# Transformer layers on eight cores: context tokens first in the input projection, LayerNorm head in three pieces, fillers moved

**Profiler page.** One profiled execution on the slowest core, in us unless ns is written; L12 is line 12 of the kernel. 1 busy time (PEld: TensorE's weight loads), 2 busy tenths in 40 slices (PEclk: granted clock), 3 DMA queues, 4 the chain that ended last, 5 costly groups with the idle time before them and its releaser, 6 DMA issues.

```text
span 3292.9 us, 36010 instructions; the slowest of 8 cores (3254.5 to 3292.9 us)
## 1 busy us (share of the span) xinstructions
PE 2598.9 (79%) x12033; PEld 1078.0 (33%) x12033; DVE 1876.0 (57%) x2386; ACT 1329.7 (40%) x1777; POOL 198.5 (6%) x234
## 2 busy tenths in 40 slices
PE   2679768898777868899767876889877795888975
PEld 2331224343232223344323222434323222333422
DVE  0444457637566547736656645763756644774664
ACT  1335444304534644313452644430453454441345
POOL 1100001001000000001100000100100000000000
PEclk9785889999888979999889888989988897999988
DMA  9832027546113014646411203654611300333201
GB/s 162 119 52 32 1 36 93 71 64 76 23 29 45 0 24 60 85 57 90 47 29 13 33 1 43 86 71 64 76 23 29 45 1 12 40 40 44 39 1 77
DMA packets 243451, 159.17 MB, mean 48 GB/s; under 512 B 39624, under 2 KB 239816, under 8 KB 243272
## 3 DMA queue, kind: packets, MB, share of 16 engines
q0 software_dynamic: 231264, 139.25, 32.5%
q1 hardware_dynamic: 12008, 17.63, 1.7%
HBM read 287.70 MB, written 8.39 MB: 90 GB/s over the span
## 4 chain that ended last, share of the span: by engine, by line
PE 43%; DVE 28%; issue 13%; ACT 13%; DMA 2%; DVEq 1%; ACTq 0%; SPq 0%
PE ps L167 43%; DVE U L167 17%; DVE xT L167 7%; ACT U L167 7%; ACT ysq L167 2%; ACT hT L167 1%; DVE lnq L167 1%; DVE hT L167 1%; DMA U<-vecpack 1%; DVE lnm L167 1%; ACT lnq L167 1%; ACT ybf L167 1%; DMA U<-x_in 1%; DVEq L162 1%; ACT xT L167 1%
## 5 line engine op out<-in xcount | busy, mean ns | idle before, releaser
L167 PE MATMUL ps<-hT,ring 128*128 128x512 bf16 x5472 | 1299.3, 396 | 270.9 <-DVE U L167 115.7
L167 PEld LDWEIGHTS ps<-hT,ring 128*128 128x128 bf16 x5472 | 543.9, 101 | 988.0 <-issue 426.9
L167 DVE SCALAR_TENSOR_TENSOR U<-ps,vecs,U 128x510 f32<-128x510 f32 (+1 forms) x704 | 699.6, 1013 | 93.8 <-ACT U L167 54.5
L167 PE MATMUL ps<-U,ring 128*128 128x512 bf16 x2496 | 627.4, 406 | 73.0 <-DVE U L167 42.4
L167 ACT ACTIVATE U<-ps,vecs 128x1024 f32<-128x1024 f32 (+3 forms) x384 | 356.9, 972 | 418.4 <-PE ps L167 418.4
L167 DVE SCALAR_TENSOR_TENSOR xT<-ps,coef,xT 128x512 f32<-128x512 f32 (+1 forms) x256 | 208.8, 816 | 477.2 <-PE ps L167 476.9
L167 DVE TENSOR_TENSOR U<-U 128x512 bf16<-128x512 f32 (+8 forms) x296 | 274.7, 928 | 275.9 <-ACT U L167 266.8
L167 ACT ACTIVATE U<-U 128x512 f32<-128x512 f32 (+1 forms) x176 | 148.4, 843 | 641.3 <-DVE U L167 641.3
L167 PEld LDWEIGHTS ps<-U,ring 128*128 128x128 bf16 x2496 | 256.6, 103 | 400.1 <-issue 153.4
L167 PE MATMUL ps<-U 128*128 128x512 bf16 (+1 forms) x736 | 270.3, 464 | 21.0 <-ACT U L167 20.5
L167 ACT ACTIVATE U<-ps 128x1024 bf16<-128x1024 f32 (+1 forms) x208 | 188.3, 919 | 122.6 <-PE ps L167 119.1
(11 more groups left out here) (66 smaller groups left out, 1249.4 us busy)
## 6 DMA issues: line engine op xcount, KB each, us to landing
ring<-w_mod POOLq DMA_DIRECT2D x48, 1024.0 KB, 10.2
ring<-w_up POOLq DMA_DIRECT2D x88, 512.0 KB, 6.5
ring<-w_down POOLq DMA_DIRECT2D x16, 896.0 KB, 9.6
ring<-w_down POOLq DMA_DIRECT2D x8, 1024.0 KB, 8.4
U<-x_in SPq DMA_DIRECT2D x12, 512.0 KB, 4.7
y<-U SPq DMA_DIRECT2D x12, 512.0 KB, 2.6
ring<-w_in POOLq DMA_DIRECT2D x32, 128.0 KB, 3.8
ring<-w_in POOLq DMA_DIRECT2D x4, 1024.0 KB, 12.2
```

The costliest lines, as they stand in the source:

```text
L167: ins = getattr(eobj, op.meth)(*op.args, **op.kw)
```

**Starting point.**

- time, median of 2 runs: 3296.87 us (3284.38 to 3309.37)
- the profiled execution: time, span of the slowest core: 3294.52 us, 3292.9 us
- spans of the eight cores: 3254.5 to 3292.9 us
- mean granted TensorE clock of the eight cores: 0.885 to 0.904
- TensorE matmul busy: 2598.9 us (79%)
- VectorE busy: 1876.0 us (57%)
- ScalarE busy: 1329.7 us (40%)
- the chain that ended last: PE 43%, DVE 28%, issue 13%, ACT 13%, DMA 2%

**Computes.**

```python
def _attend(q, k, v, sink, bias):
    s = jnp.einsum('bqhgd,bkhd->bhgqk', q, k).astype(jnp.float32) * ATTN_SCALE
    if bias is not None:
        s = s + bias
    sink_col = jnp.broadcast_to(sink.astype(jnp.float32)[None, :, :, None, None], s.shape[:-1] + (1,))
    p = jax.nn.softmax(jnp.concatenate([sink_col, s], axis=-1), axis=-1)[..., 1:]
    return jnp.einsum('bhgqk,bkhd->bqhgd', p.astype(v.dtype), v)
...
def _pool_mixer(p, w_pool, pool_scale):
...
    d = (mean - pf).astype(p.dtype)
    y = jnp.einsum('btgc,gcd->btgd', d, w_pool).reshape(B, T, POOL_W)
    return y * pool_scale


def _conv_ffn(h, w_up, conv_w, conv_b, w_down):
    T = h.shape[1]
    u = h @ w_up
    up = jnp.pad(u, ((0, 0), (1, 1), (0, 0)))
    u = up[:, :T] * conv_w[0] + up[:, 1:T + 1] * conv_w[1] + up[:, 2:] * conv_w[2] + conv_b
    a, g = jnp.split(u, 2, axis=-1)
    return (jax.nn.silu(g) * a) @ w_down


def _trunk_layer(x, mods, attend, w_in, w_pool, pool_scale, w_out, ln1_g, ln1_b,
                 w_up, conv_w, conv_b, w_down, ln2_g, ln2_b):
    sh1, sc1, g1, sh2, sc2, g2 = mods
    h = x * (1.0 + sc1) + sh1
    q, k, v, p = _project(h, w_in)
    attn = attend(q, k, v)
    pool = _pool_mixer(p, w_pool, pool_scale)
    mix = jnp.concatenate([attn, pool], axis=-1) @ w_out
    x = _layer_norm(DEEPNORM_ALPHA * x + g1 * mix, ln1_g, ln1_b)
    h = x * (1.0 + sc2) + sh2
    ff = _conv_ffn(h, w_up, conv_w, conv_b, w_down)
    x = _layer_norm(DEEPNORM_ALPHA * x + g2 * ff, ln2_g, ln2_b)
    return x, k, v
```

**Modification.** Stage A begins with context units (k, q, keys and values for the cache, pooling) and takes the latent units after them. The fillers after A are taken out; instead the third stage of each of the last two latent pooling units, which was empty, issues 16 fillers while its VectorE work runs. After attention there are 10 fillers and not 30, after E none. The 20 fillers after C become 30 inside the first slot of the feed-forward, which now does both context pairs before the two latent ones. The head of the LayerNorm tail becomes three pieces, and the pieces are given out to the column blocks as 1, 1, 1, 2, 2, 2, 1, 1 and not as 2, 1, 1, 1, 1, 1, 1, 1.

```diff
--- before.py
+++ after.py
@@ -18,7 +18,7 @@
 NEG = -30000.0
 NS = 5
 HALF_PAIRS = (14, 8)
-FILL_AB, FILL_BC, FILL_CD, FILL_EA = 40, 30, 20, 40
+FILL_AB, FILL_BC, FILL_CD, FILL_EA = 16, 10, 30, 0
 
 V_BMOD = 0
 V_PSC = 192
@@ -561,11 +561,15 @@
                 kA, kB, cpar = K_A1, K_B1, (l + 1) % 2
                 cres = ['cfA1_%d' % cpar, 'cfB1_%d' % cpar]
 
-            def head():
+            def head_a():
                 ACT(lnm[:], ps[:, sb0, :], AF.Identity, ['pb%d' % sb0], ['lnm'], scale=1.0 / D)
+
+            def head_b():
                 TT(lnq[:], lnm[:], lnm[:], ALU.mult, ['lnm'], ['lnq'])
                 STT(lnq[:], ps[:, sb1, :], 1.0 / D, lnq[:], ALU.mult, ALU.subtract, ['pb%d' % sb1, 'lnq'], ['lnq'])
                 TS(lnq[:], lnq[:], EPSP, None, ALU.add, None, ['lnq'], ['lnq'])
+
+            def head_c():
                 ACT(lnq[:], lnq[:], AF.Ln, ['lnq'], ['lnq'])
                 ACT(lnq[:], lnq[:], AF.Exp, ['lnq'], ['lnq'], scale=-0.5)
 
@@ -581,7 +585,7 @@
                             TS(hT[:, c, c0:c0 + 512], xv, cf(cpar, kA, cond, c), cf(cpar, kB, cond, c), ALU.mult, ALU.add, [xres[c]] + cres, ['hT%d%s' % (c, sgn)])
                     ACT(xv, xv, AF.Identity, [xres[c], 'vecs'], [xres[c]], bias=vecs[:, bcol + c:bcol + c + 1], scale=vecs[:, gcol + c:gcol + c + 1])
                 return f
-            return [head] + [chunk(c) for c in range(8)]
+            return [head_a, head_b, head_c] + [chunk(c) for c in range(8)]
 
         def store_block(tb):
             sgn = 'P' if tb == 0 else 'S'
@@ -622,7 +626,7 @@
                         b = dc % 2
                         ACP(ybf[b][:], xv, ['xT%d%s' % (dc, sgn)], ['ybf%d' % b])
                         ACT(ysq[b][:], xv, AF.Square, ['xT%d%s' % (dc, sgn)], ['ysq%d' % b])
-                        emit_pending(2 if dc == 0 else 1)
+                        emit_pending((1, 1, 1, 2, 2, 2, 1, 1)[dc])
 
                     def s3(dc=dc, sb0=sb0, sb1=sb1):
                         b = dc % 2
@@ -809,15 +813,18 @@
                     return [proj_stage(box, 'P', klhs, ['ring%d' % ikv]), copy_stage(box, kT[:, 0:512], ['kTP'])]
                 return [proj_stage(box, 'S', klhs, ['ring%d' % ikv]), rope_stage_a(box), None, rope_stage_b(kT[:, 512:1536], ['kTS'])]
 
-            unitsA = [ku('S'), pu(0, 'S'), qu(0, 'S'), pu(0, 'P'), qu(1, 'S'), pu(1, 'S'), qu(2, 'S'), pu(1, 'P'), qu(3, 'S'),
-                      pu(2, 'S'), qu(0, 'P'), pu(2, 'P'), qu(1, 'P'), pu(3, 'S'), qu(2, 'P'), pu(3, 'P'), qu(3, 'P'), ku('P'),
-                      vs_units(), kvp_units()]
+            def fill_stage(u, n):
+                u[2] = (lambda: filler(n))
+                return u
+
+            unitsA = [ku('P'), qu(0, 'P'), qu(1, 'P'), kvp_units(), qu(2, 'P'), pu(0, 'P'), qu(3, 'P'), pu(1, 'P'),
+                      ku('S'), pu(2, 'P'), qu(0, 'S'), pu(3, 'P'), qu(1, 'S'), pu(0, 'S'), qu(2, 'S'), pu(1, 'S'), qu(3, 'S'),
+                      fill_stage(pu(2, 'S'), FILL_AB), vs_units(), fill_stage(pu(3, 'S'), FILL_AB)]
             if l == 0:
                 for i_, pc in enumerate(range(4, 12)):
                     unitsA.insert(3 + 2 * i_, [lambda pc=pc: mods_for_layer(0, [pc])])
             run_pipeline(unitsA)
             pinned.difference_update([iq, ikv, ipp])
-            filler(FILL_AB)
             if stop == 'A':
                 raise _Stop()
 
@@ -910,7 +917,7 @@
                 ]))
             wos = [v3(ring[i], 8) for i in ios]
             proj_ln(l, 1, False, lambda dc: [wos[dc // 4][:, k, (dc % 4) * 128:(dc % 4 + 1) * 128] for k in range(8)], 8,
-                    mixrhs, lambda sgn: mixres[sgn], ['ring%d' % i for i in ios], K_G1P, 'cfG1_%d' % par, nfill=FILL_CD)
+                    mixrhs, lambda sgn: mixres[sgn], ['ring%d' % i for i in ios], K_G1P, 'cfG1_%d' % par)
             if stop == 'C':
                 raise _Stop()
             P.transfer(MIX_RES, FFN_RES)
@@ -941,12 +948,16 @@
                         (lambda r: v3(r, 8)[:, :, 256:512], w_up[l, :, 2816 + jA * 128:2816 + (jA + 2) * 128].rearrange("(k p) n -> p k n", p=128)),
                     ])
                     wu = v3(ring[iu], 8)
-                    for jj in range(2):
+                    first_slot = (hf == 0 and jp == 0)
+                    order = [(0, 'P'), (1, 'P'), (0, 'S'), (1, 'S')] if first_slot else [(0, 'P'), (0, 'S'), (1, 'P'), (1, 'S')]
+                    for oi, (jj, sgn) in enumerate(order):
                         j = jA + jj
                         jm = j - j0
                         la = [wu[:, k, jj * 128:(jj + 1) * 128] for k in range(8)]
                         lg = [wu[:, k, 256 + jj * 128:256 + (jj + 1) * 128] for k in range(8)]
-                        for sgn in 'PS':
+                        if first_slot and oi == 2:
+                            filler(FILL_CD)
+                        for sgn in (sgn,):
                             c0, n, nseq, L, _ = _seg(sgn)
                             tbi = tb_ctr[0] % 2
                             tb_ctr[0] += 1
@@ -999,7 +1010,7 @@
                                                 w_down[l, j0 * 128:(j0 + npairs) * 128, dq * 512:(dq + 1) * 512].rearrange("(k p) n -> p k n", p=128))]))
                     wds = [ring[i][:, 0:npairs * 512].rearrange("p (a b) -> p a b", a=npairs) for i in idns]
                     proj_ln(l, 2, lastl, lambda dc: [wds[dc // 4][:, k, (dc % 4) * 128:(dc % 4 + 1) * 128] for k in range(npairs)], npairs,
-                            lambda k, a, b: mT[:, k, a:b], lambda sgn: ['mT%d%s' % (k, sgn) for k in range(npairs)], ['ring%d' % i for i in idns], K_G2P, 'cfG2_%d' % par, nfill=(0 if lastl else FILL_EA))
+                            lambda k, a, b: mT[:, k, a:b], lambda sgn: ['mT%d%s' % (k, sgn) for k in range(npairs)], ['ring%d' % i for i in idns], K_G2P, 'cfG2_%d' % par, nfill=0)
                 j0 += npairs
             P.transfer(FFN_RES, IO_RES if lastl else MIX_RES)
           except _Stop:
```

**Estimate beforehand.** TensorE was taken to alternate with the two engines evacuating it, idling behind LayerNorm chains or burning fillers. Terms 32+17+36+48+12 = 145 us, discounted to 130, gave 3167 us, range 3110 to 3230.

**After the run.** Change in run time: -4.7%.

The changed kernel takes 3148.19 us (median, 3126.37 to 3252.49, 11 runs) against 3303.53 us (10 runs) before: ratio 0.9526, 95% interval 0.9485 to 0.9566. The profiled execution has a span of 3152.4 us on its slowest core, core 0; the eight cores span 3097.2 to 3152.4 us at a granted clock of 0.884 to 0.908.

What follows compares the result with a forecast made beforehand.

Steps and rivals of the forecast that it cites:

- Waits in the last token block of the output projection: Last output-projection token block: matmuls of columns 1 to 4 wait for rewritten hT; moving the tail back saves 48 us.
- The stall at block boundaries: Output projections with LayerNorm: splitting the head shrinks the 5.1 us stall by about 3 us each time, 36 us in all.
- The input projection: Input projection: context units replace fillers and idle, fewer fillers before attention; about 8 us a layer, 32 us in all.
- Fillers before the output projection: Between attention and output projection: 20 of 30 fillers go, 4.4 us a layer, 17 us in all.
- The second context slot in the feed-forward: Feed-forward entry: a second context slot (3.6 us) slips ahead of the 11.1 us wait, 12 us in all.
- The discount: Whole sum: 145 us cut to 130 us for waits that VectorE takes over.
- the other side: Changed stretches: VectorE and ScalarE bind, stalls reappear, TensorE stays longer at half clock; 3300 us, within 2% given 0.09.

**Why the prediction was right, and which terms were not.**

The forecast was 3167 us with a range of 3110 to 3230; the kernel takes 3148 us, 4.7% less than before. The direction and the total are right. The main cause is the LayerNorm part: the head of the tail in three pieces and its chunks given out later. Done alone it took 123.7 us out of the stages other than attention, where the whole change took 167 us, and brought the kernel to 0.9732 of the time before; everything else alone brought it to 0.9916. That the total comes so close is in part luck: two terms were too large and one was too small, and the clock both gave in the projections and took in the attention.

- **Waits in the last token block of the output projection.** It was said that matmuls wait for hT, the activations that they read, because both latent token blocks count as one resource, and that later chunks leave two of four waits, worth 48 us. With only the chunks moved back these waits fell by 48.6 us, the stage became 53.6 us shorter, and two waits of about 4 us remained. Mechanism and size were right.
- **The stall at block boundaries.** It was put at 36 us for all boundaries outside that last block. This is the term that was mis-sized: the LayerNorm part is worth 124 to 126 us, and the two terms said 84. In the two projections TensorE's waits for the evacuated blocks fell by 45 us (150.3 to 105.1). About 30 us more were no wait at all: its matmuls, the same ones, took 490 us before and 459 us with the LayerNorm part alone, because its time at the half clock there fell from 232 to 100 us. The sum had nothing for a clock that comes back when stalls go; it named the clock only as a loss.
- **The input projection.** 32 us were forecast, 8 for each of four layers, though only three layers have a down projection before them. Those three gave 25.5 us, layer 0 lost 4.4 us. The place was partly another than forecast: at the end of the stage, where 4 to 5 us a layer were expected, 8.8 us of fillers became 10.2 us of fillers and waiting on the slowest core, and the gain came in the waits in the middle, 8 us a layer. The fewer fillers alone gave as much as fillers, order and first slot together (52.1 against 50.7 us outside attention). The context-first order saved 2.3 us a layer and cost 11 us in layer 0, where short units reach the w_mod transfers before they have landed. That PSUM lets only three units run ahead came true: then TensorE waited 14.3 us for ScalarE.
- **Fillers before the output projection.** 17 us forecast, 17.3 us measured.
- **The second context slot in the feed-forward.** 12 us forecast, 2.5 us measured in that stage, no more than it varies between kernels that lack the new slot (1537.5 to 1544.8 us). TensorE did its 3.6 us earlier, but the latent matmuls still began 21 us after the last statistics matmul. VectorE had the convolution of both context slots (3.1 us for each) to do first afterwards, and TensorE then waited for it again and again (1.4, 0.9 and 1.8 us). The step that failed took TensorE as the limit there; that VectorE is, is read from these rows and was not tried by a run.
- **The discount and the other side.** 15 us were taken off for waits that VectorE would take over, and the other side was a TensorE that runs longer at the half clock. Outside the attention it ran shorter there (593 us a core before, 450 after). In the attention it ran longer: the stage gave back 11 us by the medians and 20 by the means, 8 of 32 attention stages were 86 us or longer where 1 had been, and the longest ran at a granted clock of 0.50 for 105 us.

The attention's clock is the open part. Each count of long attention stages below is from one execution.

- The order of the units moves the fall of the clock. In the three kernels with the context units first, all 96 attention stages began at the half clock, the clock having fallen in the wait for the last pooling unit. In the five with the old order and no fillers in the pooling units none of 160 did. With the order alone put back in the changed kernel the fall came within 1 us of the first attention matmul in the three later layers, and 10 us or more behind it in the first.
- The LayerNorm part raised the count of long stages in each of three pairs that differ in it alone: 1 to 13 in the kernel before, 6 to 24 with fewer fillers, 3 to 8 with context units first and moved fillers. It changes nothing in the attention itself.
- With the new LayerNorm and few fillers but the old order 24 were long. With the fillers in the pooling units added, 15; with the context units first and no such fillers, 6; with both, 8. In timed runs the changed kernel with its order put back took 0.9620 of the time before, where the changed kernel takes 0.9526 and is 12 us longer in its other stages. The two intervals just miss each other, so a share of the order is likely and not settled.

What decides how long the clock stays down is not shown: in the second layer of the changed kernel it fell 5.5 to 5.7 us ahead of the attention on all eight cores, and the stage took 75 us on five of them and 101 to 105 us on three.

**What to carry to other kernels.**

When an engine that evacuates PSUM works in program order, a serial chain over two engines (here ScalarE, VectorE, ScalarE) should be cut where it changes engine, with the pieces spread over as many work items; here that and later chunks gave 124 us of 3300, a quarter of it because TensorE kept its clock. Time each stage of the profile apart, core by core: in one variant a change of 177 us in all other stages was nearly half hidden by one stage that had fallen to the half clock. Where a stage takes one of two lengths, compare means and counts as well as medians. Before moving work ahead of a wait, ask which engine the stretch behind it waits for.

**What the runs showed of the hardware.**

TensorE can stay at its lower level, 1.2 GHz, while it is busy nearly all the time: 102.78 of 105 us at a granted clock of 0.50 in the attention of one core, while another core of the same execution did the same stage in 73 us at 0.82. In the changed kernel the clock fell in a wait of 6.2 to 6.6 us just before the attention (third layer), and came back 25 us after the stage had begun on one core and not before its end on another. The Trainium skill, page "TensorE: Matmul & The Clock Gate", section "What's actually happening", says that "the default state is throttled, and activity releases the throttle"; these 105 us do not agree, as the busy share of the profile has it. The cost is 25 to 30 us for each attention stage that is caught.
